# A float32 transformer layer with a mixture of experts: gate and branch projections with tokens stationary, their merged sum turned by the matrix engine

## What was changed

The gates and the branch projections use `tokens`. The gates' tile becomes token-major (partition = token, free = 2 halves of the tokens x 2048 features), with a float32r view of the same memory. Behind the first chunk of each following panel, PE transposes the 128 x 128 blocks of the merged panel (8 for each of four panels) into PSUM banks 4 to 7; ScalarE writes the high half and VectorE the low half over the gates' own memory, and stage O reads its stationary operand there and no longer from XH and XL. The last panel is turned behind O's first chunk. The operand of PLE is transposed behind O's first panel and cast while O runs. The hardware loops of PE in M and O are unrolled.

```diff
-        gates = sb("gates", [P, 2, KT, SEQ])
+        gates, gatesR = sb_pair("gates", [P, 2, KT, SEQ], F32, F32R)
+        def merged_half(lo, j):
+            return gateR[:, 0 if lo else 1, :, PANEL * j:PANEL * (j + 1)]
 # ScalarE
+            def merged_hi(j):
+                act.wait_ge(merged_ps, j + 1)
+                act.copy(merged_half(0, j), PS[:, 4 + 2 * (j % 2):6 + 2 * (j % 2), :]).then_inc(hi_ready, 1)
             for n in range(2 * NP_):
...
-                if n == 2 * NP_ - 1:
-                    act.wait_ge(units_used, 4 * (K_O - 2))
-                    for g in range(2):
-                        act.wait_ge(merged, g + 1)
-                        operand_hi(gates[:, 0, :, :], g)
+                if n % 2 == 0 and n >= 2:
+                    merged_hi(n // 2 - 1)
                 split_chunk(K_M + 2 * n + 2)
-            act.wait_ge(units_used, 4 * K_O)
-            for g in range(2, 4):
-                act.wait_ge(merged, g + 1)
-                operand_hi(gates[:, 0, :, :], g)
             for c in range(1, N_O + 1):
                 split_chunk(K_O + c)
+                if c == 1:
+                    merged_hi(NP_ - 1)
...
+                if c == 8:
+                    act.wait_ge(p_ps, 1)
+                    act.copy(XH[:, KT - 2:, :].rearrange("q a b -> q (a b)"), PS[:, B_PT, :]).then_inc(hi_ready, 1)
-            act.wait_ge(p_ps, 1)
-            act.wait_ge(units_used, 4 * K_PLE)
-            act.copy(XH[:, KT - 2:, :].rearrange("q a b -> q (a b)"), PS[:, B_PT, :]).then_inc(hi_ready, 1)
 # PE, stage G
-                    columns(K_G + s, bank_pair(P_G + j), 4 * c, c == 0, c == 3)
+                    tokens(K_G + s, bank_pair(P_G + j), 4 * c, c == 0, c == 3)
+            def turn_merged(j):
+                pe.wait_ge(merged, j + 1)
+                if j >= 2:
+                    pe.wait_ge(lo_ready, H_M + j - 1)
+                for b in range(4):
+                    for t in range(TT):
+                        c = 2 * P * (b % 2) + P * t
+                        mm = pe.transpose(PS[:, 4 + 2 * (j % 2) + b // 2, c:c + P],
+                                          gate[:, 0, t, PANEL * j + P * b:PANEL * j + P * b + P], ident[:, :])
+                mm.then_inc(merged_ps, 1)
 # PE, stages M and O
-            with pe.Fori(0, N_M // 8) as body:
-                for n in range(4):
...
-                        columns(K_M + 2 * n + c, bank_pair(P_M + n), 8 * (n % 2) + 4 * c, c == 0, c == 1, body * 32)
+            for n in range(2 * NP_):
+                pe.wait_ge(ev_dve, P_M + n - 1)
+                for c in range(2):
+                    pe.wait_ge(lo_ready, H_Y + 2 * (n % 2) + c + 1)
+                    tokens(K_M + 2 * n + c, bank_pair(P_M + n), 8 * (n % 2) + 4 * c, c == 0, c == 1)
+                    if c == 0 and n % 2 == 0 and n >= 2:
+                        turn_merged(n // 2 - 1)
+            for j in range(NP_):
+                pe.wait_ge(ev_dve, P_O + j - 1)
+                for c in range(4):
+                    pe.wait_ge(lo_ready, H_M + c + 1)
+                    tokens(K_O + 4 * j + c, bank_pair(P_O + j), 4 * c, c == 0, c == 3, merged_block)
+                    if j == 0 and c == 0:
+                        turn_merged(NP_ - 1)
+                if j == 0:
+                    ... # the four transposes of p, which stood ahead of O
 # VectorE
+            def merged_lo(j):
+                dve.wait_ge(hi_ready, H_M + j + 1)
+                dve.tensor_tensor(merged_half(1, j), PS[:, 4 + 2 * (j % 2):6 + 2 * (j % 2), :], merged_half(0, j).bitcast(F32),
+                                  ALU.subtract).then_inc(lo_ready, 1)
...
-                dve.wait_ge(units_used, 4 * (K_O + 4 * j + 4))
-                if j == NP_ - 1:
+                if j == 1:
                     dve.wait_ge(hi_ready, H_X1)
                     ...  (low half of the PLE operand)
+                dve.wait_ge(units_used, 4 * (K_O + 4 * j + 4))
```

More of the change, by code:

```diff
@@ L203, in build, with by_token @@
         HT = gates[:, 1, 4:8, :].rearrange("q a b -> q (a b)").rearrange("q (k s) -> q k s", k=FF // P)
+        def by_token(a):
+            return a[:, :, :, :].rearrange("q r k t -> q r (k t)").rearrange("q r (t d) -> q r t d", t=TT)
+        gate, gateR = by_token(gates), by_token(gatesR)
+        def merged_half(lo, j):
+            return gateR[:, 0 if lo else 1, :, PANEL * j:PANEL * (j + 1)]
         CT = gates[:, 1, 13, :]
@@ L250, in build @@
         gate_sig, merged = sem("gate_sig"), sem("merged")
+        merged_ps = sem("merged_ps")
         p_in, p_ps = sem("p_in"), sem("p_ps")
@@ L530, in gate_copy @@
                 act.wait_ge(units_used, 4 * (K_G + 4 * j + 4))
-                act.copy(gates[:, j // 4, 4 * (j % 4):4 * (j % 4) + 2, :].rearrange("q a b -> q (a b)"),
+                act.copy(gate[:, j // 4, 0, PANEL * (j % 4):PANEL * (j % 4) + PANEL],
                          PS[:, 2 * ((P_G + j) % 2), :]).then_inc(ev_act, 1)
@@ L563, in _ @@
             act.wait_ge(ev_act, P_M)
+            def merged_hi(j):
+                act.wait_ge(merged_ps, j + 1)
+                act.copy(merged_half(0, j), PS[:, 4 + 2 * (j % 2):6 + 2 * (j % 2), :]).then_inc(hi_ready, 1)
             for n in range(2 * NP_):
-                g = gates[:, n % 2, 4 * (n // 2):4 * (n // 2) + 4, :].rearrange("q a b -> q (a b)")
+                g = gate[:, n % 2, :, PANEL * (n // 2):PANEL * (n // 2) + PANEL]
                 act.activation(g, g, ACT.Sigmoid).then_inc(gate_sig, 1)
                 split_chunk(K_M + 2 * n + 1)
-                if n == 2 * NP_ - 1:
-                    act.wait_ge(units_used, 4 * (K_O - 2))
-                    for g in range(2):
-                        act.wait_ge(merged, g + 1)
-                        operand_hi(gates[:, 0, :, :], g)
+                if n % 2 == 0 and n >= 2:
+                    merged_hi(n // 2 - 1)
                 split_chunk(K_M + 2 * n + 2)
-            act.wait_ge(units_used, 4 * K_O)
-            for g in range(2, 4):
-                act.wait_ge(merged, g + 1)
-                operand_hi(gates[:, 0, :, :], g)
             for c in range(1, N_O + 1):
                 split_chunk(K_O + c)
+                if c == 1:
+                    merged_hi(NP_ - 1)
                 if c == 4:
@@ L729, in columns, with x_block, merged_block, tokens @@
                     mm.then_inc(units_used, 1)
-            def tokens(d, ps, blocks, first, last, more=0):
+            def x_block(k, t):
+                return [A[:, k, P * t:P * t + P] for A in (XH, XL)]
+            def merged_block(k, t):
+                j, b = k // 4, k % 4
+                c = 2 * P * (b % 2) + P * t
+                return [merged_half(lo, j)[:, b // 2, c:c + P] for lo in range(2)]
+            def tokens(d, ps, blocks, first, last, operand=x_block):
                 for q in range(4):
                     n = 4 * d + q
-                    unit(n, more)
+                    unit(n)
                     for t in range(TT):
                         w = [W[:, n % UBUF, :] for W in (WH, WL)]
-                        x_ = [A[:, blocks + q, P * t:P * t + P] for A in (XH, XL)]
+                        x_ = operand(blocks + q, t)
                         for i, (a, b) in enumerate(parts(x_, w)):
@@ L848, in _ @@
                         pe.wait_ge(ev_dve, P_G + j - 1)
-                    columns(K_G + s, bank_pair(P_G + j), 4 * c, c == 0, c == 3)
-            pe.wait_ge(ev_act, P_M)
-            with pe.Fori(0, N_M // 8) as body:
-                for n in range(4):
-                    pe.wait_ge(ev_dve, body * 4 + (P_M + n - 1))
-                    for c in range(2):
-                        pe.wait_ge(lo_ready, H_Y + 2 * (n % 2) + c + 1)
-                        columns(K_M + 2 * n + c, bank_pair(P_M + n), 8 * (n % 2) + 4 * c, c == 0, c == 1, body * 32)
@@ new lines, in _ @@
+            pe.wait_ge(ev_act, P_M)
+            for n in range(2 * NP_):
[13 more added lines that the diff above has]
+                if j == 0:
+                    pe.wait_ge(p_in, 48)
+                    for k in range(2):
+                        for t in range(TT):
+                            mm = pe.transpose(PS[:, B_PT, P * (2 * k + t):P * (2 * k + t) + P], pnat[:, t, P * k:P * k + P], ident[:, :])
+                    mm.then_inc(p_ps, 1)
@@ L1161, in gate_copy @@
                 dve.wait_ge(units_used, 4 * (K_G + 4 * j + 4))
-                dve.tensor_copy(gates[:, j // 4, 4 * (j % 4) + 2:4 * (j % 4) + 4, :].rearrange("q a b -> q (a b)"),
+                dve.tensor_copy(gate[:, j // 4, 1, PANEL * (j % 4):PANEL * (j % 4) + PANEL],
                                 bank2(P_G + j, 1)).then_inc(ev_dve, 1)
@@ L1189, in _ @@
                 operand_lo(QKT, H_Y, g)
+            def merged_lo(j):
+                dve.wait_ge(hi_ready, H_M + j + 1)
+                dve.tensor_tensor(merged_half(1, j), PS[:, 4 + 2 * (j % 2):6 + 2 * (j % 2), :], merged_half(0, j).bitcast(F32),
```

(16 more changed lines are left out.)

## What the kernel has to compute

```python
h = x @ w_in[i]                                   # 2048 -> 7424 columns
qa, ka, va, qb, kb, vb, ga, gb = jnp.split(h, SPLITS, axis=-1)   # ga, gb: 2048 wide each
ya = band_attention(qa, ka, va, ...)              # 256 x 1024, with sinks and a bias
yb = band_attention(qb, kb, vb, ...)              # 256 x 1024, with a bias
merged = jax.nn.sigmoid(ga) * (ya @ w_pa[i]) + jax.nn.sigmoid(gb) * (yb @ w_pb[i])
x = layer_norm(ALPHA * x + merged @ w_o[i], ln1_g[i], ln1_b[i])
...                                               # router, 16 experts, top 2
ple = jax.nn.sigmoid(x @ w_ple_gate[i]) * (p[i] @ w_ple[i])
x = layer_norm(ALPHA * x + moe + ple, ln2_g[i], ln2_b[i])
```

## Where the time went without the edit

| what | value |
|---|---|
| time, median of 3 (lowest to highest) | 1749.88 us (1749.03 to 1751.75) |
| profiled execution, its own time / its span | 1752.07 us / 1749.9 us |
| mean granted PE clock | 0.985 |
| PE busy | 1581.6 us (90%) |
| VectorE busy / ScalarE busy | 566.5 us (32%) / 438.7 us (25%) |
| read from HBM | 537.58 MB, 308 GB/s over the span |

### Its profile

The page is one execution under the profiler, slowest core; times in us unless marked ns, Lnnn a source line. Parts: engine busy times, 40 slices in busy tenths (PEclk is TensorE's granted clock), DMA queues, the critical chain, the costliest instruction groups (busy, mean ns, idle before and its releaser), DMA issues.

```text
span 1749.9 us, 22481 instructions
## 1 busy us (share of the span) xinstructions
PE 1581.6 (90%) x8954; PEld 994.0 (57%) x8954; DVE 566.5 (32%) x982; ACT 438.7 (25%) x785; POOL 86.2 (5%) x83
## 2 busy tenths in 40 slices
PE   7999999999999988999997988978879979879885
PEld 7999899999899866665423323324224324233241
DVE  4555566655566675333110001001101100110014
ACT  4444455555555453332100000000000000000001
POOL 1100033222000010000000000000000000000001
PEclk9999999999999998999999999999999999999997
DMA  8755644544655542988999999999999999999993
GB/s 303 258 189 173 193 149 141 191 145 145 228 198 185 192 144 70 366 337 339 418 409 415 415 410 418 412 409 420 410 410 420 410 414 417 410 416 414 410 419 133
DMA packets 156697, 540.54 MB, mean 309 GB/s; under 512 B 11296, under 2 KB 14048, under 8 KB 139488
## 3 DMA queue, kind: packets, MB, share of 16 engines
q1 hardware_dynamic: 155056, 533.36, 79.5%
q0 software_dynamic: 1152, 4.24, 0.7%
q10 hardware_dynamic: 432, 2.16, 0.3%
HBM read 537.58 MB, written 2.15 MB: 308 GB/s over the span
## 4 chain that ended last, share of the span: by engine, by line
PE 61%; DMA 23%; SPq 10%; DVE 3%; issue 2%; ACT 1%; POOL 0%; DVEq 0%; ACTq 0%
PE PS L727 24%; DMA ring<-in_w 15%; PE PS L740 12%; PE PS L992 10%; SPq L396 10%; DMA XL_too<-in_w 7%; PE PS L979 6%; PE PS L954 4%; PE PS L800 1%; PE PS L821 1%; PE PS L811 1%; PE PS L766 1%; PE PS L1002 1%; PE PS L749 0%; PE PS L888 0%
## 5 line engine op out<-in xcount | busy, mean ns | idle before, releaser
L1083 DVE TENSOR_TENSOR WL<-ring,WH 128x512 fp32r<-128x512 f32 x416 | 289.9, 704 | 265.8 <-ACT WH L472 262.1
L472 ACT CAST WH<-ring 128x512 fp32r<-128x512 f32 x416 | 255.4, 620 | 309.0 <-PE PS L727 168.0
L727 PE MATMUL PS<-XH,WH 128*128 128x256 f32 x1152 | 330.7, 287 | 1.6 <-DVE S L1108 1.6
L727 PE MATMUL PS<-XL,WH 128*128 128x256 f32 x1152 | 327.1, 284 | 0.0
L727 PE MATMUL PS<-XH,WL 128*128 128x256 f32 x1152 | 326.8, 284 | 0.0
L979 PE MATMUL PS<-ring,gates 128*64 128x512 f32 x976 | 229.9, 597 | 42.1 <-DMA ring<-in_w 42.1
L727 PEld LDWEIGHTS PS<-XH,WH 128*128 128x128 f32 x1152 | 222.0, 193 | 7.4 <-issue 4.7
L727 PEld LDWEIGHTS PS<-XL,WH 128*128 128x128 f32 x1152 | 222.2, 193 | 0.0
L727 PEld LDWEIGHTS PS<-XH,WL 128*128 128x128 f32 x1152 | 222.2, 193 | 0.0
L979 PEld LDWEIGHTS PS<-ring,gates 128*64 128x64 f32 x976 | 76.5, 136 | 182.6 <-issue 182.5
L992 PE MATMUL PS<-ring,gates 128*64 128x512 f32 x640 | 149.5, 612 | 11.0 <-DVE gates L1396 8.4
(11 more groups left out here) (194 smaller groups left out, 1348.2 us busy)
## 6 DMA issues: line engine op xcount, KB each, us to landing
ring<-in_w SPq DMA_DIRECT2D x202, 1024.0 KB, 18.6
ring<-in_w_in SPq DMA_DIRECT2D x66, 1024.0 KB, 5.2
XH_too<-in_w SPq DMA_DIRECT2D x58, 1024.0 KB, 18.7
XL_too<-in_w SPq DMA_DIRECT2D x58, 1024.0 KB, 18.5
QKT<-in_w SPq DMA_DIRECT2D x33, 1024.0 KB, 18.2
VB<-in_w SPq DMA_DIRECT2D x33, 1024.0 KB, 18.9
ring<-in_w_o SPq DMA_DIRECT2D x12, 1024.0 KB, 5.0
ring<-in_w_ple_gate SPq DMA_DIRECT2D x12, 1024.0 KB, 5.0
```

Of the source, the lines that this page charges most:

```text
L472: act.copy(WH[:, n % UBUF, :], slot(k)[:, UNIT * q:UNIT * q + UNIT]).then_inc(wh_ready, 1)
L727: mm = pe.matmul(o[:, m, :], a, b, start=(first and q == 0 and m % 2 == 0 and i == 0), stop=(last and q == 3 and i == 2), skip_group_check ...
L1083: dve.tensor_tensor(WL[:, n % UBUF, :], slot(k)[:, UNIT * q:UNIT * q + UNIT], WH[:, n % UBUF, :].bitcast(F32), ALU.subtract).then_inc(wl_r ...
```

## On the chip

Change in run time: -0.6%.

The changed kernel takes 1740.01 us (median of 4 runs, 1737.36 to 1740.70), the kernel before 1749.91 us beside it: a ratio of 0.994, interval 0.9924 to 0.9956. It is faster by about 10 us; 23 were forecast, and 1740 lies above the stated range.

A forecast was written before the change was run, and what follows sets the result against it. The prediction took PE as the bound: 13 us saved in G, 6.5 in M, 6 between M and O, 1 at PLE, less 4 for transposes, about 23 in all, giving 1727 us, 8 times in 10 between 1720 and 1738.

The forecast's parts named there:

- PE bounds the stages, and attention does not take over: Stages G and M: PE bounds where the change acts; attention may eat some of the saving, so nothing is taken off.
- The way feared, attention's own chain as the bound: G's attention steps: bound by VectorE, ScalarE and GpSimd, 0.8 us more for each of 32, ending at 1753 us; same 0.03.
- about 0.41 us a chunk: G and M: half as many stationary loads save about 0.4 us a chunk, 13 us in G and 6.5 us in M.
- Between M and O the chain left PE for 6.76 us [...] 6 us saved.: Between M and O: O's first chunk now covers the last product, sum and casts; half a microsecond remains, 6 us saved.
- The 32 new transposes that turn the merged sum cost 4 us.: Merged sum's turns: 32 new transposes at an estimated 0.12 us each, 4 us with the switching, against the gain.
- Casting the operand of PLE: Behind O: the early operand of PLE takes a cast and a subtraction away, an estimated 1 us saved.
- The saving shifts the whole end.: Behind 700 us: DMA engines carry the experts, but PE's progress releases their loads, so the about 23 us should reach the end.

## Looking back

### Why the forecast was right in direction and wrong in size

The change made the kernel 9.9 us faster, 1749.91 to 1740.01 us. The main cause is the form of the gates' and the branch projections' matmuls: 24 matmuls of 512 columns take the place of 48 of 256. With those two stages put back to 256 tokens moving, and the rest of the change kept, the kernel took 1753.83 us; with tokens held as in the change but each matmul cut in two, it took 1753.39 us; the kernel before took 1752.09 us beside both. All of the gain hangs on how many columns each matmul, with its weight load, streams.

Two steps make up nearly all of the missing 12.3 us (23 forecast, 10.7 on the chains): the price of a chunk was too high, 6.8 us over both stages, and a stretch taken for empty was not, 5.1 us. In what follows G is the gates' stage, M that of the two branch projections, and O the output projection behind M; V is the stage ahead of G, which held tokens already.

Point by point:

- **PE bounds the stages, and attention does not take over.** Right. After the change the chain through the gates' stage is still PE's alone, and an attention step costs PE the same 1.59 us (0.63 + 0.37 + 0.59) as before. The way feared, attention's own chain as the bound, did not come.
- **"about 0.41 us a chunk" saved**, as half the matmuls stream the same columns. Wrong in size; measured 0.25 us in G and about 0.30 us in M. The price came from two averages that do not compare: 8 chunks of stage V at the full clock, and all 16 chunks of M, whose first 29.05 us ran at a granted clock of 0.95. At the full clock a 256-column matmul begins every 119.9 ns and a 512-column one every 226.9 ns. 256 columns more cost 107.0 ns, and what is left over in either is about 13 ns (106.7 and 213.3 ns are 256 and 512 columns at 2.4 GHz), so 24 matmuls fewer are worth 24 x 13 = 0.31 us. These 13 ns are those of a matmul together with its weight load of 128 x 128: no run gave the two different counts. The loads' share stays open. At the full clock in M their records fill the stretch with 256 columns (64.64 of 64.64 us) and not with 512 (52.37 of 62.90 us). Where an attention step follows each chunk, the ends of the chunk give back 0.06 us more. G: 8.0 us for 13 forecast. M: 93.69 us before, 89.0 us after (97.04 us less three turns and the 5.45 us of O's first chunk), 4.7 us for 6.5.
- **"Between M and O the chain left PE for 6.76 us [...] 6 us saved."** The prediction took the stretch between the two stages, in which the chain ran through VectorE and ScalarE, for idle time of PE. This is the step whose reading failed altogether. PE was not idle there: it ran the 24 matmuls of O's first chunk (549.98 to 555.70 us), behind four transposes, and waited 0.86 us. The list of the chain's longest pieces had left the chunk out, since the chain followed VectorE at that time; the chain's row of O read 360 matmuls where O's 16 chunks have 384, and those 24 were the sign. With that chunk made to wait for the last panel, the kernel before became 8.5 us slower than its own runs beside it (1760.10 against 1751.61 us); had the stretch been empty, nothing would have changed. Covering what was idle was worth 0.9 us.
- **The 32 new transposes that turn the merged sum cost 4 us.** Right: 3.5 us, 0.87 us for each eight. Done twice, each turn took 1.75 us.
- **Casting the operand of PLE, the small projection behind O, while O runs gives 1 us.** Right where it was looked for, 1.3 us; but 1.0 us was lost again up to the experts. There the second half of PLE took 5.36 us at a granted clock of 0.55, 4.69 us at 0.64 before, and the experts' first gather 10.31 us at 0.70, 9.94 us at 0.73 before. In the other runs the same half of PLE took 4.46 to 5.71 us, so this term moves from run to run by as much as it is worth. No run undid it alone.
- **The saving shifts the whole end.** Right: 10.6 us where the gather for the second pair of experts begins (839.90 and 829.26 us), 11.3 us at the end of the span.

With the terms as measured the sum is 8.0 + 4.7 + 0.9 - 3.5 + 1.3 - 1.0, 10.4 us, and with 0.3 us of small differences at the stage borders it is the 10.7 us of the two chains.

The Trainium skill, TensorE: Matmul & The Clock Gate, section Back-to-back issue gap, puts the isolated gap from one matmul to the next at its columns over 2.4 GHz and 2.5 ns more; by that figure an estimate for a chunk is 24 x 2.5 = 0.06 us, some 3 us for the 48 chunks of the two stages. This case measured 13 ns for a matmul with its load and 8.0 + 4.7 = 12.7 us, and the measurement decides.

### What to carry to other kernels

Where PE is the bound and each matmul has its own 128 x 128 weight load, count matmuls: the same columns in half as many cost 13 ns less for each one saved, so a 512-wide moving operand was worth the new transposes here (12.7 us for 3.5 us), whichever operand is held. Take prices for such a sum from a stretch at the full granted clock, on both sides. And before a gap in the chain of waits is booked as gain, look at the busy time of the bounding engine within it, and count its instructions in the rows next to it.

### What the runs showed of the hardware

- An idle PE costs more than its idle time. After 5.9 us without work, 14 matmuls of 512 columns took 6.04 us in place of 3.18 us, 2.9 us more; after 3.8 us, granted 0.81 on the way, the work behind began at 0.50 and cost 2.75 us more. After 0.86 us nothing of the kind was seen: the chunk behind it began its matmuls 0.23 us apart.
- The 13 ns show at the upper clock alone. In the run in which O's first chunk was made to wait, the starts from 554.85 to 559.97 us are 12 steps of 426.7 ns, which is 512 columns at 1.2 GHz: nothing on top that the rows can show. The Trainium skill, TensorE: Matmul & The Clock Gate, section Wait — 56ns, not 53.3ns?, says the same of its smaller constant: the extra appears only once the array runs at 2.4 GHz. This trace agrees in kind; in size it has 13 ns, in 256- and in 512-column matmuls alike.
- The 13 ns are not a price of every matmul. The experts' up products hold 64 columns and come in pairs that begin together. In the changed kernel, at a granted clock of 1.00 (start us, duration us):

```profile
685.18 0.59 PE L1007 MATMUL PS<-ring,gates 128*64 128x512 f32 x1
685.19 0.59 PE L1007 MATMUL PS<-QKT,gates 128*64 128x512 f32 x1
...
688.18 0.59 PE L1007 MATMUL PS<-ring,gates 128*64 128x512 f32 x1
```

Seven pairs take 3.00 us, 214.3 ns for each matmul of 512 columns, where one with 128 columns held takes 226.9 ns. Whether the smaller load or the pairing saves the 13 ns stays open.
